# Summing the squares of twelve RMS norms on GpSimd, with one product on TensorE, in a transformer layer

## What was changed

For twelve of the twenty norms of a tile (`ADDED`: norm 1 of tiles 0 to 2, norm 2 of all tiles, norm 3 of tiles 0 to 3) GpSimd adds the eight squares by seven additions in f32, the last of which writes bf16 over `sqb[7]`, and PE makes one product of it. In the feed-forward their squares 0 to 5 stand one step earlier, two in each of its last three quarters, and 6 and 7 in the first quarter of the norm's step. In norm 0 the squares of tiles 3 and 4 stand one step earlier, and their scalings are spread over two steps. In the last step the eight updates of tile 4 stand ahead of the scalings of tile 3, and the last tile is stored in four pieces and not two. The loads of `ckn` and `cvn`, whose place `ssum` shares, wait for the adds.

```
+ADDED = [(1, 0), (1, 1), (1, 2)] + [(2, t) for t in range(5)] + [(3, t) for t in range(4)]
...
-            if sq and dc in (2, 4):
-                squares(*sq, range(2 * dc - 4, 2 * dc))
+            if sq and dc in (0, 2):
+                squares(*sq, range(2 * dc, 2 * dc + 4))
...
-    SQ = {0: {(0, 1): (0, 2), (0, 2): (0, 3), (0, 3): (0, 4), (10, 1): (1, 0), (10, 2): (1, 1), (10, 3): (1, 2)},
-          2: {(1, 0): (2, 2), (1, 1): (2, 3), (0, 2): (2, 4), (9, 2): (3, 0), (9, 3): (3, 1), (9, 4): (3, 2), (10, 4): (3, 3)}}
-    NM = {0: {(1, 1): (0, 2), (1, 2): (0, 3), (1, 3): (0, 4), (9, 3): (1, 0, 0), (10, 2): (1, 0, 4), (9, 4): (1, 1, 0),
+    SQ = {0: {(0, 1): (0, 2), (1, 1): (0, 3), (1, 2): (0, 4), (10, 1): (1, 0), (10, 2): (1, 1), (10, 3): (1, 2)},
+          2: {(1, 0): (2, 2), (1, 1): (2, 3), (1, 2): (2, 4), (9, 2): (3, 0), (9, 3): (3, 1), (9, 4): (3, 2), (10, 4): (3, 3)}}
+    NM = {0: {(1, 1): (0, 2), (0, 2): (0, 3, 0), (1, 2): (0, 3, 4), (0, 3): (0, 4, 0), (1, 3): (0, 4, 4), (9, 3): (1, 0, 0), (10, 2): (1, 0, 4), (9, 4): (1, 1, 0),
...
-          2: {(0, 0): (2, 1), (0, 1): (2, 2, 0), (1, 1): (2, 2, 4), (1, 2): (2, 4, 0), (0, 3): (2, 4, 4), (10, 2): (3, 0, 0),
+          2: {(0, 0): (2, 1), (0, 1): (2, 2, 0), (1, 1): (2, 2, 4), (0, 3): (2, 4, 0), (1, 3): (2, 4, 4), (10, 2): (3, 0, 0),
...
-                if sq and q < 2:
+                if sq and sq not in ADDED and q < 2:
                     squares(*sq, range(4 * q, 4 * q + 4))
+                if sq in ADDED and q == 0:
+                    squares(*sq, range(6, 8))
+                if soon in ADDED and q > 0:
+                    squares(*soon, range(2 * q - 2, 2 * q))
...
         for dc in range(NCH):
             down(ph, *pend[0], dc)
-            if ph == 2:
-                scale(3, 3, range(dc, dc + 1))
...
     squares(3, 4)
+    scale(3, 3)
     norm(3, 4)
     scale(3, 4)
...
+                    if (ph, t) in ADDED:
+                        e.wait_ge(sq_add, adds(ph, t))
+                        e.matmul(banks[u.b], ones_b[:], sqb[:, 7, :], start=True, stop=True).then_inc(ps_full[u.b], 1)
+                        continue
...
-                            if c < 7:
-                                e.wait_ge(sq_free, before * 7 + c + 1)
+                            if c < 7 and divmod(before, NT) in ADDED:
+                                e.wait_ge(sq_add, adds(*divmod(before, NT)) - 7 + max(c, 1))
+                            elif c < 7:
+                                e.wait_ge(sq_free, products(before) * 7 + c + 1)
...
                 u = u_ada[17]
                 e.wait_ge(ps_full[u.b], u.full)
+                e.wait_ge(sq_add, adds(1, 2))
...
+                elif what == "sq" and p[1:3] in ADDED:
+                    n, t, cs = p[1:]
+                    for c in cs:
+                        if c == 0:
+                            continue
+                        e.wait_ge(sq_full, (n * NT + t) * NCH + c + 1)
+                        i = adds(n, t) - 7 + c
+                        if i > 1:
+                            e.wait_ge(sq_add, i - 1)
+                        e.tensor_tensor(ssum[:] if c < 7 else sqb[:, 7, :], sqb[:, 0, :] if c == 1 else ssum[:], sqb[:, c, :],
+                                        ALU.add).then_inc(sq_add, 1)
...
-                for h in range(2):
-                    e.wait_ge(fin_norm, 8 * t + 4 * h + 4)
-                    e.dma_start(out=y_fm[t, :, h * 2048:(h + 1) * 2048],
-                                in_=xT[:, HOME[t], 4 * h:4 * h + 4].rearrange("p c n -> p (c n)")).then_inc(d_y, 16)
+                k = 4 if t < 4 else 2
+                for c in range(0, NCH, k):
+                    e.wait_ge(fin_norm, 8 * t + c + k)
+                    e.dma_start(out=y_fm[t, :, c * TILE:(c + k) * TILE],
+                                in_=xT[:, HOME[t], c:c + k].rearrange("p c n -> p (c n)")).then_inc(d_y, 16)
```

More of the change, by code:

```diff
@@ L210, in feed_forward @@
         pend = []
-        for g, t in FIRST + MIDDLE + LAST[ph // 2]:
+        order = FIRST + MIDDLE + LAST[ph // 2]
+        for k, (g, t) in enumerate(order):
             fno[ph, g, t] = len(fsteps)
@@ L215, in feed_forward @@
             sq, nm = SQ[ph].get((g, t)), NM[ph].get((g, t))
+            soon = SQ[ph].get(order[k + 1]) if k + 1 < len(order) else None
             todo = []
@@ L386, in build @@
         d_st = [sem(f"d_st{i}") for i in range(4)]
-        sq_full, sq_free = sem("sq_full"), sem("sq_free")
+        sq_full, sq_free, sq_add = sem("sq_full"), sem("sq_free"), sem("sq_add")
         rs_exp, tm_full, h_done, fin_norm = sem("rs_exp"), sem("tm_full"), sem("h_done"), sem("fin_norm")
@@ L432, in build @@
         adas = [put(f"adas{i}", [128, 4096], BF16, R0 + 92160 + 8192 * i) for i in range(3)]
+        ssum = put("ssum", [128, 512], F32, R0 + 116736)
         w_vn = put("w_vn", [128, NCH, 512], BF16, R0 + 65536)
@@ L481, in d_ada_of, with adds, products @@
             return d_ada[3] if piece == 3 else d_ada[(piece - 1) % 3 if piece >= 4 else piece]
+        def adds(n, t):
+            return 7 * (ADDED.index((n, t)) + 1)
+        def products(i):
+            return len([n for n in range(i) if divmod(n, NT) not in ADDED])
         ADA_LOADS = {p: 16 if p <= 3 else 16 * ((p - 4) // 3 + 2) for p in range(18)}
@@ L1213, in sp @@
             for t in range(NT):
-                for h in range(2):
-                    e.wait_ge(fin_norm, 8 * t + 4 * h + 4)
-                    e.dma_start(out=y_fm[t, :, h * 2048:(h + 1) * 2048],
-                                in_=xT[:, HOME[t], 4 * h:4 * h + 4].rearrange("p c n -> p (c n)")).then_inc(d_y, 16)
-            e.wait_ge(d_y, 16 * 2 * NT)
+                k = 4 if t < 4 else 2
[3 more added lines that the diff above has]
+                                in_=xT[:, HOME[t], c:c + k].rearrange("p c n -> p (c n)")).then_inc(d_y, 16)
+            e.wait_ge(d_y, 16 * (2 * NT + 2))
             for d in d_st:
```

## The computation

```
def rmsnorm(x, g):
    x32 = x.astype(jnp.float32)
    y = x32 * lax.rsqrt(jnp.mean(x32 * x32, axis=-1, keepdims=True) + EPS)
    return y.astype(x.dtype) * g

def modulate(x, g, shift, scale):
    return rmsnorm(x, g) * (1.0 + scale) + shift

def swiglu(h, w_gate, w_up, w_down):
    return (jax.nn.silu(h @ w_gate) * (h @ w_up)) @ w_down

def macaron_layer(x, mod, mixer, ...):
    sh1, sc1, gt1, shm, scm, gtm, sh2, sc2, gt2 = (mod[:, i, None, :] for i in range(N_MOD))
    x = x + 0.5 * gt1 * swiglu(modulate(x, norm_ffn1, sh1, sc1), f1_gate, f1_up, f1_down)
    y, aux = mixer(modulate(x, norm_mix, shm, scm))
    x = x + gtm * y
    x = x + 0.5 * gt2 * swiglu(modulate(x, norm_ffn2, sh2, sc2), f2_gate, f2_up, f2_down)
    return x, aux
...
y = rmsnorm(x, norm_final)
```

## Where the time went without the edit

| | |
|---|---|
| time, median of 3 runs | 1958.69 us (1955.33 to 1966.05) |
| profiled execution | 1955.41 us, span 1953.9 us |
| cores | 1945.7 to 1953.9 us, granted clock 0.975 to 0.985 |
| PE busy | 1829.5 us, 94% |
| VectorE busy | 1201.8 us, 62% |
| ScalarE busy | 643.1 us, 33% |
| GpSimd busy | 158.9 us, 8% |
| L564, 160 products of norms | 43.9 us busy, 22.6 us idle before them |
| chain that ended last | PE 84%, of it L578 38%, L535 20%, L594 19%, L564 2% |

### Profiler output for the unedited kernel

The page is one execution under the profiler, slowest core; times in us unless marked ns, Lnnn a source line. Parts: engine busy times, 40 slices in busy tenths (PEclk is TensorE's granted clock), DMA queues, the critical chain, the costliest instruction groups (busy, mean ns, idle before and its releaser), DMA issues.

```text
span 1953.9 us, 31066 instructions; the slowest of 8 cores (1945.7 to 1953.9 us)
## 1 busy us (share of the span) xinstructions
PE 1829.5 (94%) x10240; PEld 829.9 (42%) x10240; DVE 1201.8 (62%) x1723; ACT 643.1 (33%) x944; POOL 158.9 (8%) x180
## 2 busy tenths in 40 slices
PE   2899999999999998998887999999999999999996
PEld 1334444444444443444333444444444444444442
DVE  1376666666667834665775434356776666666677
ACT  2552111111114645773787222234611111111144
POOL 1000000000000000126542000000000000000000
PEclk9899999999999998999998999999999999999998
DMA  9943324333112553331220411071021111111114
GB/s 186 224 87 51 67 46 70 62 55 55 34 33 98 143 106 77 58 80 39 68 66 17 104 32 33 17 194 44 1 55 33 23 23 32 33 33 33 33 44 172
DMA packets 20711, 129.88 MB, mean 66 GB/s; under 512 B 2384, under 2 KB 3152, under 8 KB 11344
## 3 DMA queue, kind: packets, MB, share of 16 engines
q0 software_dynamic: 12672, 74.89, 22.7%
q1 hardware_dynamic: 7888, 53.02, 7.5%
HBM read 179.19 MB, written 23.59 MB: 104 GB/s over the span
## 4 chain that ended last, share of the span: by engine, by line
PE 84%; DVE 4%; DMA 4%; issue 4%; ACT 3%; POOL 1%; another core or an unknown queue 0%; DVEq 0%; ACTq 0%; POOLq 0%; SPq 0%
PE ps L578 38%; PE ps L535 20%; PE ps L594 19%; PE ps L723 2%; DMA ada<-w_ada 2%; PE ps L681 2%; PE ps L564 2%; DVE tmpn L1012 1%; ACT sqb L849 1%; DMA nv_na<-vst 1%; DMA wslot<-f1w 1%; POOL ropet L1139 1%; DMA wslot<-f2w 1%; DVE xT L950 1%; PE ps L552 1%
## 5 line engine op out<-in xcount | busy, mean ns | idle before, releaser
L578 PE MATMUL ps<-hT,wslot 128*128 128x512 bf16 x3520 | 839.4, 381 | 17.1 <-ACT hT L810 14.6
L950 DVE SCALAR_TENSOR_TENSOR xT<-ps,scal,xT 128x512 f32<-128x512 f32 x880 | 620.6, 744 | 217.9 <-PE ps L594 217.0
L578 PEld LDWEIGHTS ps<-hT,wslot 128*128 128x128 bf16 x3520 | 346.0, 98 | 441.3 <-issue 32.0
L594 PE MATMUL ps<-actb,wslot 128*128 128x512 bf16 x1760 | 456.1, 381 | 10.6 <-DVE xT L950 6.3
L820 ACT ACTIVATE sgb<-ps 128x512 f32<-128x512 f32 x220 | 130.9, 595 | 803.7 <-PE ps L578 803.4
L594 PEld LDWEIGHTS ps<-actb,wslot 128*128 128x128 bf16 x1760 | 169.7, 98 | 222.2 <-issue 24.2
L939 DVE TENSOR_TENSOR actb<-ps,sgb 128x512 bf16<-128x512 f32 x220 | 152.1, 691 | 161.6 <-PE ps L578 158.2
L535 PE MATMUL ps<-hT,w_g 128*128 128x512 bf16 x640 | 144.7, 379 | 0.0
L1033 DVE TENSOR_TENSOR tmpn<-ps,tmpn 128x512 f32<-128x512 f32 x80 | 55.3, 692 | 121.6 <-PE ps L535 121.6
L846 ACT ACTIVATE sqb<-tmpn 128x1024 bf16<-128x1024 f32 (+4 forms) x104 | 96.9, 948 | 74.5 <-DVE tmpn L1012 59.9
L810 ACT ACTIVATE hT<-tmpn,scal 128x512 bf16<-128x512 f32 x120 | 84.1, 720 | 87.8 <-DVE tmpn L927 87.2
(11 more groups left out here) (97 smaller groups left out, 1128.7 us busy)
## 6 DMA issues: line engine op xcount, KB each, us to landing
adas<-w_ada POOLq DMA_DIRECT2D x17, 1024.0 KB, 11.2
wslot<-f1w POOLq DMA_DIRECT2D x11, 1024.0 KB, 9.4
wslot<-f2w POOLq DMA_DIRECT2D x11, 1024.0 KB, 7.9
xT<-x_fm SPq DMA_DIRECT2D x5, 2048.0 KB, 17.9
scrX<-xT SPq DMA_DIRECT2D x5, 2048.0 KB, 7.7
xT<-scrX SPq DMA_DIRECT2D x5, 2048.0 KB, 12.5
y_fm<-xT SPq DMA_DIRECT2D x10, 1024.0 KB, 3.9
csT<-c_cs SPq DMA_DIRECT2D x16, 512.0 KB, 3.5
```

The costliest lines, as they stand in the source:

```text
L578: mm = e.matmul(banks[u.b], wv[:, c, j * 128:(j + 1) * 128], hT[:, c, tsl(t)], start=(c == 0), stop=(c == 7))
L594: mm = e.matmul(banks[u.b], wdv[:, j, dc * 128:(dc + 1) * 128], actb[k % 3][:, j, :], start=(j == 0), stop=(j == G - 1))
L950: e.scalar_tensor_tensor(xT[:, HOME[t], dc, :], banks[u.b], scal[:, ph, 2, dc, kind(t):kind(t) + 1], xT[:, HOME[t], dc, :], ALU.mult, ALU. ...
```

## On the chip

Change in run time: -0.82%.

The kernel takes 1941.83 us (median of 9 runs, lowest 1939.88) against 1958.72 us for the kernel before, measured beside it: ratio 0.9918, 95% interval 0.9893 to 0.9943, 16.9 us less. The profiled execution took 1941.55 us, its slowest core (3) 1940.0 us. PE works 19 us less, VectorE 13 us more and GpSimd 104 us more.

What follows compares the result with a forecast made beforehand. The prediction took PE to set the time where the change acts, with VectorE the limit at the end. It summed -18 - 4 - 3 + 3 = -22 us, so 1937 us, range 1928 to 1949.

Steps and rivals of the forecast that it cites:

- -18 for products: Twelve norms lose seven PE products each, 84 x 0.216 = 18 us, all on the path.
- -4 for the first norms: Norm 0, tiles 3 and 4: starting them a step earlier returns about 4 of some 5.7 us of PE waits.
- -3 for the end: Last step: updates first close VectorE's 2.21 us gap, and smaller stores save perhaps 1 us more: 3 us.
- +3 for a crowded VectorE: Last stretch: VectorE already has 54.00 of 67 us; steps scaling a whole tile take back about 3 us.
- smaller stores: Stores of the last tile, at the end: made smaller, they save perhaps 1 us more.
- The step that failed: VectorE beside GpSimd's adds: the trace shows its time per instruction no longer there, so no price was given.
- Adds in time: GpSimd's chain in each changed norm: seven adds at 1.3 us, 9.1 us, should end 4 us ahead of the product.
- The forecast's way to slower: All twelve norms: adds end some 3.5 us behind their slot, PE stands 42 us, 1979 us; chance of slower 0.03.

## Looking back

### Why the prediction was right, and where it missed

The forecast was 1937 us (range 1928 to 1949), faster, by a sum of -18 for products, -4 for the first norms, -3 for the end and +3 for a crowded VectorE. The kernel took 1941.83 us, 16.9 us less than before where 22 were forecast. The main cause of the outcome is the work taken from a full PE, 84 products of 0.216 us or 18 us: with the products put back behind the adds the kernel took 1960.46 us, and nothing of the gain was left. But the adds and the order that they need cost most of these 18 us again. With the twelve sums alone changed (first norms, end and last stores as before) the kernel took 1951.15 us, 7.1 us less than before, where the forecast's terms for them, -18 and +3, give 15. The moved first norms, the new end and the smaller stores gave the other 9.3 us, where 7 were forecast. So one part was forecast at twice its size, the other came out larger than forecast, and that the total is not further from 1937 us is in part luck.

**Products, right in the work, too high in what arrives.** The forecast let all 18 us reach the end. Three of the norms at the end of feed-forward 2 gave 4.5 of 4.5 us; the three of norm 1 with what follows gave 1.9 of 4.5, the five of norm 2 gave 1.3 of 7.6, and the last of the twelve, in the last step, lost 1.0 us (with eight products for it again this step took 30.6 us to its last scaling, and 31.6 with the sum on GpSimd). With the adds cut to eight columns the same stages gave 4.5, 4.3, 4.5 and 0.4 us, 13.7 in all.

**The step that failed: no price for the adds.** The forecast said that VectorE's instructions take no more time where GpSimd works beside them, so the adds cost VectorE nothing. The instructions that the trace before shows beside GpSimd all lie in the attention stage and read PSUM. The scalings of a norm read two tensors of SBUF, and 35 of them ran beside an add: 1.17 us on average against 0.744, up to 1.68, in all 15 us more of VectorE. The updates, from PSUM and one tensor of SBUF, stayed at 744 ns. With the adds cut to eight columns the scalings took 744 ns and the kernel 1936.5 to 1937.1 us; with fills that keep GpSimd busy for the same 106 us but read nothing, 743 ns and 1936.89 us. So what the adds read costs 5 us of the kernel's time. By stages the fills return 2.4 us around the end of feed-forward 0, 2.7 us at the start of feed-forward 2 and 1.5 us at the end. The Trainium skill, SBUF — State Buffer, section Who interferes with whom, states this rule: a VectorE instruction with two SBUF inputs contends with a GpSimd instruction that reads SBUF, and not with one that only writes it. The changed kernel (1.17 us beside adds) and the one with fills (743 ns beside them) agree with it; the adds of eight columns read SBUF too, and no hold-up is to be seen in the 22 scalings beside them (0.743 us).

**Adds in time, nearly.** An add takes 1.16 us when nothing holds it (1.3 was taken), and the chain ended ahead of its product in eleven of twelve norms, 0.6 to 10.7 us before the product starts on core 3, where 4 us was forecast. In the twelfth, in the output projection, where scalings stand beside the adds and five adds took 7.69 us and not 5.8, PE waited 2.7 us. The forecast's way to slower, a wait of 3.5 us in all twelve norms, did not come about.

**First norms, too small.** Starting the squares of tiles 3 and 4 a step earlier was priced at 4 us. With these norms, the end's order and the last stores put back, and the twelve sums kept, the kernel took 1951.15 us, and the stage of the first norms 163.4 us and not 157.0: 6.4 us.

**The end, too large.** The new order and smaller stores were priced at 3 us. Updates ahead of scalings closed VectorE's gap of 2.21 us. With the old order and two stores put back the last stage is 1.4 us longer. The smaller stores of the last tile saved nothing: 5.0 us from the end of the last scaling to the end of the span, against 4.6 with two stores. From the last step's start to the end it is 37.0 us where it was 37.4. The crowding of VectorE that the forecast priced at 3 us shows in this stage: even with adds of eight columns seven products fewer gave 0.4 us there and not 1.5. With the last of the twelve norms back on eight products the last stage took 35.8 us, 1.2 us less than with the change, and the kernel 1942.66 us, no different from the change.

**What stays open.** With eight-column adds the norms in the output projection and at the start of feed-forward 2 still give only 4.5 of 7.6 us. PE waits 2.9 us there, where it waited for nothing before. Half of this, 1.4 us near 1427 us in the changed kernel, is at tile 4, whose sum and scalings the change puts one step later. No run puts that order back, so what it costs is not separated from VectorE's own load. Of the 9.3 us by which the change is ahead of the twelve sums alone, the stages place 7.8 us.

### What to carry to other kernels

An idle engine is not free: before work is moved to GpSimd, look at which VectorE instructions will run beside it. Here those that read PSUM and one tensor of SBUF were not touched; those that read two tensors of SBUF took 1.17 us and not 0.744 beside its adds. Put GpSimd's reading work where VectorE has room or works from PSUM, as in the attention stage, and leave out the one unit that falls where VectorE already sets the time.

Work taken from a full engine is worth its whole time only while no other engine stands just behind it: the same seven products gave 1.5 us a norm where PE never had to wait for VectorE, and 0.4 us in the last step even with adds that cost VectorE nothing.

Run the parts of a change one by one. The sums that give this change its name were worth 7.1 us alone, and the reordering beside them 9.3.

### What the runs showed of the hardware

- A GpSimd add of 128x512 in f32 takes 1.15 to 1.16 us undisturbed and 1.31 us on average beside a scaling, up to 1.71 us (1.24 over all 84): the hold-up goes both ways. Adds of eight columns take 0.28 us on average.
- A fill of 128x1392 f32 on GpSimd takes 1.26 us and costs a VectorE instruction with two SBUF inputs nothing.
- Stages in which PE is full repeat to 0.1 us from core to core and from profile to profile (67.3 us, 62.8 us, 380.2 us), while the attention stage varies by 4 to 6 us and the first stage by up to 4 us from core to core. In a stage that repeats so well a difference of 1 us can be read from one profile, where times that spread over 3 us could not show it.
